# Interleave the per-head-pair q projection with the attention sweep

## The diff under test

The q projection becomes a generator, `q_pair(hp)`, with seven yields for each of its four 128-token tiles. Pair 0 is run to its end before the sweep. Pairs 1 to 3 are started when the sweep begins the two heads of the pair before, and two steps of the generator are emitted behind each iteration of the sweep. The rsqrt of the norm (Ln and Exp on ScalarE) is now done per token tile and no longer once per pair. The generator uses PSUM banks 5 and 7, so the row sums lose bank 5 and have bank 4 for all heads; at a head's end VectorE copies the bank to SBUF and takes the reciprocal there. Score matmuls wait only for their own pair of `qT`.

```diff
@@ -207,7 +207,8 @@
     qT = UQ[:, 0:12 * 512].rearrange("p (c n) -> p c n", c=12)
     R_u = [Res(f"u{c}") for c in range(8)]
     R_cv = [Res(f"cv{c}") for c in range(8)]
-    R_qT = [Res(f"qT{i}") for i in range(4)]
+    R_qT2 = [[Res(f"qT{hp}_{i}") for i in range(4)] for hp in range(4)]
+    R_qT = [r for rr in R_qT2 for r in rr]
     smaF = UQ[:, :].bitcast(F32)
     R_sma = [Res(f"sma{i}") for i in range(8)]
     attn = sb("attn", [128, 8, 512], BF16)
@@ -792,37 +793,41 @@
                 ACT_copy(cqT[:, :, tt * 128:(tt + 1) * 128], ptv[:, 0:384].rearrange("p (k n) -> p k n", k=3),
                          [], [R_pt, R_cqT[tt]])
             csl = [load_cs(g * 4 + tt) for tt in range(4)]
-            def q_front(hp):
+            QB = [5, 7]
+            qbc = [0]
+
+            def qbank():
+                i = QB[qbc[0] % 2]
+                qbc[0] += 1
+                return banks[i], R_bank[i]
+
+            def q_pair(hp):
                 wu, R_wuc = wu_sb[hp % 2], R_wu[hp % 2]
                 sch.dma("pool", wu, w_uq[:, hp * 384:(hp + 1) * 384].rearrange("(k p) n -> p k n", p=128), R_wuc,
                         writes=[R_wuc] + R_cv + R_alias + R_sma)
                 qb, R_qb = qb2[hp % 2], R_qb2[hp % 2]
                 sB = stB[:, (hp % 2) * 8:(hp % 2) * 8 + 8]
                 R_sB = R_stB[hp % 2]
-                pbs = []
                 for tt in range(4):
-                    pb, R_pb = gbank()
+                    pb, R_pb = qbank()
                     PE_mm([(pb[:, 0:384], cqT[:, kc, tt * 128:(tt + 1) * 128], wu[:, kc, :], kc == 0, kc == 2)
                            for kc in range(3)], [R_cqT[tt], R_wuc], [R_pb])
-                    pbs.append((pb, R_pb))
-                for tt in range(4):
-                    pb, R_pb = pbs[tt]
+                    yield
                     pbv = pb[:, 0:384].rearrange("p (j d) -> p j d", j=2)
                     for j in range(2):
                         jk, R_jk = jslot(DH)
                         ACT(jk, pbv[:, j, :], AF.Square, [], [R_pb, R_sB[tt]] + R_jk,
                             accum_out=sB[:, tt * 2 + j:tt * 2 + j + 1])
-                rstd_inplace(sB[:, 0:8], 1.0 / DH, R_sB)
-                for tt in range(4):
-                    pb, R_pb = pbs[tt]
-                    pbv = pb[:, 0:384].rearrange("p (j d) -> p j d", j=2)
+                    yield
+                    rstd_inplace(sB[:, tt * 2:tt * 2 + 2], 1.0 / DH, [R_sB[tt]])
+                    yield
                     for j in range(2):
                         sc_ = sB[:, tt * 2 + j:tt * 2 + j + 1]
                         ACT(qb[tt][:, j * 128:(j + 1) * 128], pbv[:, j, 0:128], AF.Identity,
                             [R_sB[tt]], [R_pb, R_qb[tt]], scale=sc_)
                         DVE_stt(qrf[tt][:, 0, j, :], pbv[:, j, 128:192], sc_, gq[:, 128:192],
                                 ALU.mult, ALU.mult, [R_sB[tt], R_const], [R_pb, R_qrf[tt]])
-                for tt in range(4):
+                    yield
                     cst, R_cs = csl[tt]
                     q0 = qrf[tt]
                     s1b = cst[:, 64:96].unsqueeze(1).broadcast_to([128, 2, 32])
@@ -830,34 +835,28 @@
                     csb = cst[:, 0:64].unsqueeze(1).broadcast_to([128, 2, 64])
                     DVE_tt(q0[:, 1, :, 0:32], q0[:, 0, :, 32:64], s1b, ALU.mult, [R_cs, R_qrf[tt]], [R_qrf[tt]])
                     DVE_tt(q0[:, 1, :, 32:64], q0[:, 0, :, 0:32], s2b, ALU.mult, [R_cs, R_qrf[tt]], [R_qrf[tt]])
+                    yield
                     DVE_tt(q0[:, 0, :, :], q0[:, 0, :, :], csb, ALU.mult, [R_cs, R_qrf[tt]], [R_qrf[tt]])
                     DVE_tt(qb[tt][:, 256:384].rearrange("p (j d) -> p j d", j=2), q0[:, 0, :, :], q0[:, 1, :, :],
                            ALU.add, [R_qrf[tt]], [R_qb[tt]])
-
-            def q_back(hp):
-                qb, R_qb = qb2[hp % 2], R_qb2[hp % 2]
-                for tt in range(4):
-                    pt, R_pt = gbank()
+                    yield
+                    pt, R_pt = qbank()
                     ptv = bf(pt[:, :])
                     PE_tr([(ptv[:, 0:128], qb[tt][:, 0:128], 128), (ptv[:, 128:256], qb[tt][:, 128:256], 128),
                            (ptv[:, 256:384], qb[tt][:, 256:384], 128)], [R_qb[tt], R_const], [R_pt])
                     ACT_copy(qT[:, 2 * hp:2 * hp + 2, tt * 128:(tt + 1) * 128],
                              ptv[:, 0:256].rearrange("p (k n) -> p k n", k=2),
-                             [], [R_pt, R_qT[tt]] + R_u + R_cv + R_alias + R_sma)
+                             [], [R_pt, R_qT2[hp][tt]] + R_u + R_cv + R_alias + R_sma)
                     ACT_copy(qT[:, 8 + hp, tt * 128:(tt + 1) * 128], ptv[:, 256:384],
-                             [], [R_pt, R_qT[tt]] + R_u + R_cv + R_alias + R_sma)
-
-            q_front(0)
-            for hp in range(4):
-                if hp + 1 < 4:
-                    q_front(hp + 1)
-                q_back(hp)
-
-            gpool[0] = [7]
-            R_qTall = R_qT
+                             [], [R_pt, R_qT2[hp][tt]])
+                    yield
+
+            interleave([q_pair(0)])
+
             SB = [0, 1, 6]
             LOOK = 2
             its = [(h, kt) for h in range(8) for kt in range(NT)]
+            PER_PAIR = 2 * NT
 
             def emit_S(i):
                 h, kt = its[i]
@@ -866,28 +865,43 @@
                 krX = krTa if h % 2 == 0 else krTb
                 PE_mm([(Sb[:, :], KT[:, h, ks], qT[:, h, :], True, False),
                        (Sb[:, :], krX[:, ks], qT[:, 8 + h // 2, :], False, True)],
-                      [R_KT[kt]] + R_qTall, [R_Sb])
+                      [R_KT[kt]] + R_qT2[h // 2], [R_Sb])
                 P_, R_P = Pb[i % NPB], R_Pb[i % NPB]
                 ACT(P_[:, :], Sb[:, :], AF.Exp, [R_KT[kt], R_const], [R_Sb, R_P], scale=sck[:, kt, h:h + 1],
                     bias=negB[:, 0:1])
 
             for i in range(min(LOOK, len(its))):
                 emit_S(i)
+            qg = None
             for i, (h, kt) in enumerate(its):
+                ip = i % PER_PAIR
+                if ip == 0 and i // PER_PAIR + 1 < 4:
+                    qg = q_pair(i // PER_PAIR + 1)
+                if qg is not None and ip >= PER_PAIR - 6:
+                    interleave([qg])
+                    qg = None
                 if i + LOOK < len(its):
                     emit_S(i + LOOK)
                 Ob, R_Ob = banks[2 + h % 2], R_bank[2 + h % 2]
-                Rb, R_Rb = banks[4 + h % 2], R_bank[4 + h % 2]
+                Rb, R_Rb = banks[4], R_bank[4]
                 P_, R_P = Pb[i % NPB], R_Pb[i % NPB]
                 PE_mm([(Ob[:, :], V[:, kt, h * 128:(h + 1) * 128], P_[:, :], kt == 0, kt == NT - 1)],
                       [R_KT[kt], R_P], [R_Ob])
                 PE_mm([(Rb[:, :], ones_b[:], P_[:, :], kt == 0, kt == NT - 1)], [R_P, R_const], [R_Rb])
                 if kt == NT - 1:
                     rc, R_rc = ftile()
-                    sch.op("dve", lambda e, rc=rc, Rb=Rb: e.reciprocal(out=rc[:, :], in_=Rb[:, :]),
+                    sch.op("dve", lambda e, rc=rc, Rb=Rb: e.tensor_copy(out=rc[:, :], in_=Rb[:, :]),
                            [], [R_Rb, R_rc])
+                    sch.op("dve", lambda e, rc=rc: e.reciprocal(out=rc[:, :], in_=rc[:, :]), [R_rc], [R_rc])
                     DVE_tt(attn[:, h, :], Ob[:, :], rc[:, :], ALU.mult, [R_rc],
                            [R_Ob, R_attn[h], R_wq] + R_knb)
+                if qg is not None:
+                    for _ in range(2):
+                        try:
+                            next(qg)
+                        except StopIteration:
+                            qg = None
+                            break
             gpool[0] = list(range(8))
 
             if g + 1 < NG:
```

## The computation

```python
def hybrid_layer(x, ...):                       # x: (B, 2048, 1024)
    h = rms_norm(x, norm_g)
    proj = einsum('bsd,de->bse', h, w_in)
    c_q, c_kv, k_rope, gate_a, conv_in, gate_c, mg_a, mg_c = split_columns(proj)
    q = einsum('bsr,re->bse', rms_norm(c_q, q_lora_g), w_uq).reshape(B, S, 8, 192)
    kv = einsum('bsr,re->bse', rms_norm(c_kv, kv_lora_g), w_ukv).reshape(B, S, 8, 256)
    k_nope, v = kv[..., :128], kv[..., 128:]
    k = concatenate([k_nope, k_rope broadcast to the 8 heads], -1)
    q = rms_norm(q, q_head_g); k = rms_norm(k, k_head_g)       # per head, over 192
    q, k = rotary embedding on the last 64 of 192 columns
    attn = softmax(q @ k.T / sqrt(192)) @ v                     # dense, 8 heads
    y_a = einsum('bse,ed->bsd', attn * silu(gate_a), w_o_attn)
    ...                                                         # convolution branch -> y_c
    merged = sigmoid(mg_a) * y_a + sigmoid(mg_c) * y_c
    return x + einsum('bsd,de->bse', merged, w_out)
```

## Where the time went without the edit

| What | Value |
|---|---|
| Time, median of 3 runs | 6704.15 us (6668.06 to 6919.35) |
| Profiled execution: its own time | 6673.42 us |
| Its span (slowest core) | 6671.9 us (cores 6627.1 to 6671.9) |
| PE busy | 4531.0 us, 68% of the span |
| ACT busy | 2842.9 us, 43% |
| DVE busy | 1754.7 us, 26% |
| POOL busy | 1002.9 us, 15% |
| Mean granted TensorE clock, slowest core | 0.826 of full |

### Profiler output for the unedited kernel

One profiled execution on the slowest core, in us unless ns is written; L12 is line 12 of the kernel. 1 busy time (PEld: TensorE's weight loads), 2 busy tenths in 40 slices (PEclk: granted clock), 3 DMA queues, 4 the chain that ended last, 5 costly groups with the idle time before them and its releaser, 6 DMA issues.

```text
span 6671.9 us, 74549 instructions; the slowest of 8 cores (6627.1 to 6671.9 us)
## 1 busy us (share of the span) xinstructions
PE 4531.0 (68%) x23952; PEld 2168.6 (33%) x23952; DVE 1754.7 (26%) x3739; ACT 2842.9 (43%) x6036; POOL 1002.9 (15%) x1126
## 2 busy tenths in 40 slices
PE   2364974975866745677687597593477768759758
PEld 1232432432432322233233243242233423424424
DVE  4512312312312242121221221233312222223123
ACT  2424714614515453271371371464427237237145
POOL 0012112121121100202202201210020220221121
PEclk7687987987987867888888798796688888879879
DMA  2345374474563622609519538443160951953844
GB/s 70 79 77 50 43 124 49 59 115 42 70 108 41 86 60 58 68 9 140 68 16 143 59 35 139 50 53 86 47 86 9 141 68 18 151 53 34 136 49 61
DMA packets 992696, 475.01 MB, mean 71 GB/s; under 512 B 906414, under 2 KB 953262, under 8 KB 992316
## 3 DMA queue, kind: packets, MB, share of 16 engines
q0 software_dynamic: 948000, 352.78, 44.0%
q1 hardware_dynamic: 44316, 117.46, 5.5%
HBM read 692.06 MB, written 33.29 MB: 109 GB/s over the span
## 4 chain that ended last, share of the span: by engine, by line
PE 56%; DMA 13%; ACT 11%; DVE 11%; issue 7%; POOL 1%; DVEq 0%; ACTq 0%; SPq 0%; POOLq 0%
PE pb L362 54%; DMA s_xt<-x 4%; ACT s_junk L379 3%; ACT s_f32w L379 2%; DMA s_attn<-w_in 2%; DVE s_UQ L385 2%; DMA s_UQ<-w_uq 2%; PE pb L373 1%; DMA s_ws<-w_o 1%; DMA s_ws<-w_out 1%; DVE s_qrf L388 1%; ACT s_qb L379 1%; DVE s_f32w L385 1%; ACT s_UQ L382 1%; DVE s_qrf L385 1%
## 5 line engine op out<-in xcount | busy, mean ns | idle before, releaser
L379 ACT ACTIVATE s_Pb<-pb,s_negB,s_sck 128x512 bf16<-128x512 f32 x1536 | 1192.9, 777 | 156.8 <-PE pb L362 30.6
L362 PE MATMUL pb<-s_hT,s_ws 128*128 128x512 bf16 x4608 | 1078.5, 391 | 114.6 <-DMA s_ws<-w_in 33.9
L109 POOL DMA_DIRECT2D s_ws<-w_in x576 | 508.7, 888 | 3176.0 <-PE pb L362 3173.0
L362 PE MATMUL pb<-s_UQ,s_diag 128*128 128x512 bf16 x2976 | 770.7, 424 | 221.2 <-DVE s_UQ L385 193.7
L362 PEld LDWEIGHTS pb<-s_hT,s_ws 128*128 128x128 bf16 x4608 | 459.3, 100 | 702.5 <-issue 200.4
L362 PE MATMUL pb<-s_UQ,s_KT 128*128 128x512 bf16 x1536 | 593.5, 386 | 12.2 <-ACT s_UQ L382 12.2
L887 DVE RECIPROCAL s_f32w<-pb 128x512 f32<-128x512 f32 x96 | 322.4, 3358 | 1028.9 <-PE pb L362 1028.9
L362 PE MATMUL pb<-s_Pb,s_V 128*128 128x512 bf16 x1536 | 586.2, 382 | 1.9 <-ACT s_Pb L379 1.9
L362 PE MATMUL pb<-s_Pb,s_ones_b 128*128 128x512 bf16 x1536 | 585.7, 381 | 0.0
L379 ACT ACTIVATE s_junk<-pb 128x128 bf16<-128x128 f32 (+4 forms) x912 | 284.0, 313 | 633.9 <-PE pb L362 343.8
L362 PEld LDWEIGHTS pb<-s_UQ,s_diag 128*128 128x128 bf16 x2976 | 310.1, 106 | 644.1 <-issue 378.1
(11 more groups left out here) (107 smaller groups left out, 5144.8 us busy)
## 6 DMA issues: line engine op xcount, KB each, us to landing
s_ws<-w_in POOLq DMA_DIRECT2D x576, 256.0 KB, 6.7
s_diag<-diag_scr POOLq DMA_DIRECT2D x96, 992.0 KB, 5.4
s_xt<-x SPq DMA_DIRECT2D x144, 512.0 KB, 5.8
s_ws<-w_pw POOLq DMA_DIRECT2D x96, 256.0 KB, 5.8
s_ws<-w_o POOLq DMA_DIRECT2D x96, 256.0 KB, 10.7
s_ws<-w_out POOLq DMA_DIRECT2D x96, 256.0 KB, 11.6
y<-s_xt SPq DMA_DIRECT2D x48, 512.0 KB, 5.9
s_UQ<-w_uq POOLq DMA_DIRECT2D x48, 288.0 KB, 4.5
```

The lines of the kernel that those rows point to most:

```text
L109: e.dma_start(out=out, in_=in_, **kw).then_inc(semh, 16)
L362: ins = e.matmul(o, lhsT=l, rhs=r, start=s0, stop=s1)
L379: sch.op("act", lambda e: e.activation(out=out, in_=in_, func=func, **kw), reads, writes)
```

## On the chip

Run time went up by 5.5%.

Timed beside the kernel before, the change is 5.5% slower: the ratio is 1.055, with a 95% interval of 1.044 to 1.066. The best runs are 7010.73 us with the change and 6657.38 us without. Core 3's span is 7009.1 us against 6671.9 before, at the same mean clock of 0.826.

What follows compares the result with a forecast made beforehand. It took the q projection as a serial ScalarE/VectorE chain and the sweep as TensorE-bound. 36 - 54 - 4 = -22 us a group, some 250 us lost over 12 groups, shaded to 220: 6900 us, range 6680 to 7130.

Steps and rivals of the forecast that it cites:

- The saving: Serial q projection, 63 us a group: three pairs leave it, pair 0 remains at 27 us, so 36 us a group saved.
- the cost of a pair in the sweep: Sweep with q work woven in: 18 us a pair, 54 a group, from ScalarE work, waits and clock.
- the wait before the transposes: Pairs 1 to 3 in the sweep: waits at transposes and bank hand-overs, 1.5 to 2 us a tile, 7 a pair.
- ScalarE's load beside that: Sweep: ScalarE's q work is 11 us a pair with separate rsqrts; 4 fit into gaps, 7 don't.
- lower clock: Sweep with q work: TensorE about half busy over a tile, so its clock falls; 4 us a pair added.
- The rival that ScalarE's load alone sets the length: Heads with q work, follow-up rival: ScalarE has too much beside the Exps; head stays at 32 us or more; no chance given.
- The bank: Row sums at each head's end: the single bank adds about 0.5 us a head, 4 a group.
- The strongest way to the other side: Sweep: lookahead hides waits, clock stays full; a group loses 21 + 4, gains 36; kernel about 6560 us.

## Afterwards

### Why the prediction had the direction right and the size too small

**The main cause.** The change takes three head pairs out of a serial q projection and emits them between the iterations of an attention sweep in which TensorE was already busy for 86.84 of 87 us. Each 128-token tile of q is a chain of about 6.5 us from its projection matmul through squares, Ln, Exp, scalings and rotation to its transposes, and the change puts the transposes only three iterations behind the matmul, about 3 us of TensorE's work. TensorE keeps its order, so it stands in front of the transposes for 2.3 to 3.6 us a tile with score matmuls queued behind them. In one such head that is 12.1 us, and after most of these waits some matmuls run at the lower clock level. With the dependence of the transposes on their tile cut (they read a tile that was ready long before, so the queries are other ones) and every operation left in its place, the head fell from 33.7–35.9 us to 24.4–24.9 us, and its granted clock rose from 0.78–0.91 to 1.00 in 23 of 24 heads. With the transposes emitted a tile later, and nothing else changed but the banks, it fell to 24.0–24.7 us and the kernel took 6671.7 us against 6655.92 for the kernel before: the loss was gone.

**The saving was sized rightly.** The prediction had the serial stage shrink by 36 us in each of the 12 groups. It went from 63.2 to 27.4 us, 35.8 less, with 6.5 us for each tile. The reason given for the 63 us, a chain through ScalarE and VectorE, was only a part of it. The waits of the kernel before on core 3 have a line that the prediction did not name:

```profile
PE pb L362 <- DMA s_UQ<-w_uq: 308.5, 24, 15.1
```

TensorE waited 308.5 us for the w_uq weights of later pairs, 25.7 us a group, partly beside ScalarE's and VectorE's work on the pair before; how much of the 35.8 us this was is not shown. With the change it waits for these weights 11.2 us in all.

**The step that failed is the cost of a pair in the sweep, above all the wait before the transposes.** The prediction put a pair at 18 us: 7 for ScalarE work that does not fit, 7 for waits (1.5 to 2 us a tile), 4 for the clock. It priced the waits by the last scaling, whose results the transposes need 2.2 us later and meet after 1.3 us, and did not set the tile's whole chain of 6.5 us, which it had itself, against the 3 us from the projection matmul to the transposes. Measured on core 3 in one group, a head with q work, the first of its pair, took 34.14 us against 13.81, 20.3 more:

| Part of a pair's cost, us | Forecast | Measured |
|---|---|---|
| TensorE idle before the transposes | 7 | 12.1 |
| ScalarE's load beside that | 7 | none seen |
| lower clock | 4 | at most 4.8 |
| TensorE's own q matmuls and transposes | 0 | 2.6 |
| row-sum bank, in this head | counted apart | 0.3 |
| not assigned | | 0.5 |

The 4.8 is what a mean clock of 0.86 can cost in 34.14 us. The 2.6 is 0.66 us a tile at the full clock: work that moved into a stage bound by TensorE and was left out of the sum. So that the total came within 2.3 us of 18 is in part luck: a wait that was 5 us too small and a missing 2.6 stood against 7 us of ScalarE load that did not show beside the wait. The other two pairs of that group cost 20.0 and 21.7 us. Over the group the sweep grew by 65.2 us (112.7 to 178.0) where 58 were forecast, so a group lost 29.4 us and not 22. Twelve such groups make 353 us; core 3's span grew by 337, and the best runs, 7010.73 and 6657.38 us, lie 353 apart. The forecast had 264 for twelve groups, wrote it as some 250 and cut it to 220 because the clock's loss might not come. It came.

**Waits and load do not add.** The prediction counted ScalarE's overload and the waits as a sum. They cover each other. With the transposes a tile later, a head still takes 24.0 to 24.7 us, about 8 more than TensorE's 16.4 us of work; with the squares, Ln and Exp of the norm left out besides (the scalings then take pair 0's factors) it takes 21.4 to 22 us. So removing a wait of 12.1 us and a clock loss of up to 4.8 us returned 10, not 17: ScalarE's load and the hand-overs between engines had been hidden under the wait. Of the 8 us, 2.6 to 2.9 belong to that ScalarE work; of the other 5, TensorE's remaining waits for transposes, Exps and the row-sum bank make 3.6. Whether another order would remove these was not tried.

**The rival that ScalarE's load alone sets the length** falls: it asked for 32 us or more a head with the wait gone, and the head took 24 to 25 us. **The bank** cost what was said: with one row-sum bank and the copy put alone into the kernel before, each head took 14.27 us against 13.81, 0.46 against 0.5 forecast.

**The strongest way to the other side** was that the two iterations of lookahead hide the waits. They can't: the lookahead gives ScalarE its scores early, but the wait is TensorE's own, and the scores of the next iteration stand behind it. Where the wait was removed by later transposes the clock did stay full in nearly all of these heads, yet the kernel came out at 6671.7 us and not at 6560, because what was left there came to 10 us a head and not to the 7 of that estimate.

### What to carry to other kernels

When work is woven into a loop that one in-order engine already fills, count two things for that engine: its own share of the new work, and, for every operation that depends on a chain through other engines, the chain's length against the work that stands between its start and that operation. If the chain is longer, put the dependent operation further back: a tile later brought 7010.73 us down to 6671.7 here. Spreading the steps thinner, one behind an iteration in place of two, also helped (6730.53 us), but it can run the chain into another slow operation, as it did here into a 3.35 us reciprocal that held DVE, ACT and then PE. And waits and load don't add: taking the longest away uncovers the next.

### What the runs showed of the hardware

In the kernel before the granted clock stayed at 1.00 once a sweep was under way. In the changed kernel it fell in the heads in which TensorE idled (0.86 and 0.79 over two of them) and was still 0.94 over a head behind one of them, in which TensorE was never idle. The length of one wait does not tell whether it falls. In one head of the changed kernel, from 1199.46 us on, matmuls took 0.63 us in place of 0.38 behind a wait of 3.29 us. Later in that head, on core 3:

```profile
1215.49 0.33 PE L374 MATMUL pb<-s_ident,s_qb 128*128 128x128 bf16 x3 [3.56 <-DVE s_qb L386]
1215.66 0.38 PE L363 MATMUL pb<-s_UQ,s_KT 128*128 128x512 bf16 x1
...
1222.65 0.33 PE L374 MATMUL pb<-s_ident,s_qb 128*128 128x128 bf16 x3 [2.90 <-DVE s_qb L386]
...
1224.13 0.63 PE L363 MATMUL pb<-s_Pb,s_ones_b 128*128 128x512 bf16 x1
```

Behind the longer wait of 3.56 us the matmuls kept 0.38 us, and behind the one of 2.90 us they were back at 0.63 after about 1 us of work. In the kernel that emits one step of q work behind each iteration in place of two, two heads of core 3 (the columns of the earlier trace rows) differ in the same way:

```profile
1127.54:1149.16 21.62, 17.12 (x75) 6.87 (x74) 7.85 (x15) 15.81 (x37) 0.76 (x1) 0.92 0.05 3
...
1170.01:1190.46 20.45, 15.67 (x75) 6.38 (x74) 7.85 (x15) 15.80 (x37) 2.55 (x4) 1.00 0.05 4
```

The first had a longest wait of 2.17 us and a clock of 0.92, the second one of 2.45 us and a clock of 1.00. The Trainium skill, "TensorE: Matmul & The Clock Gate", section "HAM oscillation — how this bites in real kernels", describes a TensorE that waits for DMAs between short bursts and starts every burst cold. These traces agree in part: here the waits are for other engines, and bursts start at either level.

The reciprocal of 128x512 fp32 took 3.35 us from SBUF and 3.36 us from PSUM: where its operand lies did not matter, so the copy of 0.69 us ahead of it only serves to free the bank.
